# The convolved input projection of a two-block layer stack: held weight blocks with summed halves

## The chip, the cores and the metric

One core of one Trainium2 chip runs the whole program in one launch. The metric is device time in microseconds from launch to end, the median over several executions. One further execution is profiled; its trace gives the rows below. Engines are TensorE (PE, with its weight loads PEld), VectorE (DVE), ScalarE (ACT), GpSimd (POOL) and SyncE (SP, which issues the loads).

## The reference

Two transformer-like blocks follow each other on 256 tokens of width 1024, in fp32: a gated feed-forward, a mixer with a state-space branch and an attention branch, a second feed-forward, then a second mixer with its own feed-forward and a last norm. The part that matters here is the input of the state-space branch:

```python
z, xbc, dt_raw, q, k, v, gate_logits = jnp.split(u @ w_in[l], IN_SPLITS, axis=-1)   # u: 256 x 1024
xbc = jax.nn.silu(causal_dwconv(xbc, conv_w, conv_b))     # 3072 channels, 4 taps along the tokens
xs, bm, cm = jnp.split(xbc, [SSD_D_INNER, SSD_D_INNER + SSD_GROUPS * SSD_STATE], axis=-1)
dt = jax.nn.softplus(dt_raw + dt_bias)
```

z (2048 wide) goes through silu, xs (2048) is the scan's input, bm and cm (512 each) its projections, dt its step sizes; the decay rates and their running sums follow from dt.

## The kernel before

**Products of three.** Every fp32 product of an activation x and a weight w is made of three in the fast fp32r format: high x by high w, high x by low w, low x by high w. XT holds the normed activations, transposed, 8 blocks of 128 features; for each block the 256 tokens' high parts (XTH) and behind them the low parts (XTL). Weights arrive from HBM in units of 1 MB into a ring of five slots (RAW). ScalarE copies a unit's high part into WH (`split_hi`, L499), VectorE subtracts and leaves the low part in WL (`split_lo`, L1106), which is RAW's own place. `w_lo` counts units that are ready, `w_used` units that TensorE has used; SP loads a unit when the one five back is used. Both engines split three units ahead of the one that they work on.

**The stage.** The order of units is written out by hand in the list XZ: three z halves, the step sizes dt, then the twelve x units of 256 channels in pairs, with a z half behind every pair but the first: x0 x1, x2 x3 z11, x4 x5 z20, x6 x7 z21, x8 x9 z30, x10 x11 z31. Each engine walks this list in its own queue, in order, and they meet at semaphores.

- TensorE, x unit n (`channels`, L1829 to L1831): the unit's two halves of 128 channels, each 8 feature blocks of three products (a weight block of 128x128, 256 tokens moving), both into the two halves of bank n % 2. It waits for `conv_done` of unit n - 2, which read the bank last. Ahead of the second half of x0 it turns the step sizes (`turn_step_sizes`), which waits for VectorE's sum of them. Behind units 1 to 8 it turns the previous unit's result (`turn_x`, L2062, four 128x128 transposes). Behind x5 it makes the running sums of the decays (L2090, L2092), behind x11 it transposes B.
- ScalarE, x unit n: first tap with bias out of PSUM into CONV, one instruction per half (L722), then `split_hi`, then it waits for the other taps and puts silu into XSIL (L733). For a z unit it splits and, at a second half, activates two tiles (L707). For dt it copies the low half, runs three small exponentials, loads the silu table and activates the first z.
- VectorE, x unit n: three taps by two halves (L1399) added into CONV out of PSUM, `x_keep` of the previous turned unit (L1341), then `split_lo`. For a z unit only `split_lo`; behind z11 the decay rates (L1368 to L1385), a chain of small dependent instructions.

The feed-forwards use another form of the product (`block`, L1900 and L1903): high and low activations lie beside each other and move together, 512 columns, under one high weight block, and the low weight blocks follow with 256 columns. The result has two halves of 256 columns that must be added: ScalarE copies the low half out of PSUM (L545), VectorE adds (L1150). The step sizes use it too (L1851, L1854).

**Behind the stage** come the first projection unit of attention, and the scan in nine steps r, in each of which TensorE has one or two attention units beside the scan's own products (L2126 to L2144); ScalarE makes the decay matrices (L789, L792) and VectorE multiplies them (L1457).

Of the kernel before, what the change touches and what calls it, by code (L numbers as in the profile page):

```python
# [7 lines left out]
ALU = mybir.AluOpType  # L8
ACT = mybir.ActivationFunctionType
# [6 lines left out]
P = 128  # L16
D = 1024
KD = D // P
NT = 2
TOK = NT * P  # L20
# [35 lines left out]
for _n in range(6):  # L56
    XZ += [("x", 2 * _n, 0), ("x", 2 * _n + 1, 0)] + ([("z", 1 + _n // 2, _n % 2)] if _n else [])
Z_AT = {(n, h): m for m, (k, n, h) in enumerate(XZ) if k == "z"}
DT_AT = XZ.index(("dt", 0, 0))
U_QKV = U_XZ + len(XZ)  # L60
# [135 lines left out]
def program(nc, w, out):  # L196
    with ExitStack() as ctx:
# [55 lines left out]
        T1, B0 = SCR[:, 2048:2560], SCR[:, 2560:3072]  # L253

        DT_LOW, DT_SUM = B0[0:SSD_HEADS, 0:TOK], B0[0:SSD_HEADS, TOK:2 * TOK]
        SG = SCR[:, 0:512].rearrange("p (t c) -> p t c", t=NT)
# [24 lines left out]
        def head_sm(q):  # L281
# [36 lines left out]
        conv_1, conv_done, conv_silu, x_turned, x_kept = map(  # L318
            sem, ("conv_first_tap", "conv_done", "conv_silu", "x_turned", "x_kept"))
        dt_raw, z_kept, qkv_kept = map(sem, ("dt_raw", "z_kept", "qkv_kept"))  # L320
        dt_low, dt_sum, dt_turned, beside_lo = map(sem, ("dt_low_kept", "dt_sum", "dt_turned", "beside_unit_half"))
# [66 lines left out]
        def slot(c):  # L388
            return c % RING
# [97 lines left out]
        def _(act):  # L487
# [215 lines left out]
            def z_silu(n, a, b):  # L703

                for t in range(NT):
                    chunk_tile(a, b, t)
                    nc.scalar.activation(BUF2[:, t, n * 512:(n + 1) * 512], PS[z_bank(n, t)][:], ACT.Silu).then_inc(z_kept, 1)  # L707

            for m, (kind, n, h) in enumerate(XZ):
                c = U_XZ + m  # L710
                if kind == "x":

                    if n == 6:
                        act.wait_ge(cums, 1)
                        nc.scalar.activation(CUMT[:], PS[3][0:2 * SSD_HEADS, P:2 * P], ACT.Copy).then_inc(cum_kept, 1)
                    act.wait_ge(w_used, c + 1)
                    if n:
                        act.wait_ge(conv_silu, n)
                    for f in range(2):
                        j = 2 * n + f  # L720
                        tap = GC["conv_w"] + 3 * XBC_TILES + j
                        ins = nc.scalar.activation(CONV[:, f * TOK:(f + 1) * TOK],  # L722
                                                   PS[n % 2][:, f * TOK:(f + 1) * TOK], ACT.Identity,
                                                   scale=COLS[:, tap:tap + 1],
                                                   bias=COLS[:, GC["conv_b"] + j:GC["conv_b"] + j + 1])
                    ins.then_inc(conv_1, 1)
                    split_hi()
                    act.wait_ge(conv_done, n + 1)
                    if n < 8:
# [363 lines left out]
        def _(dve):  # L1093
# [245 lines left out]
            def x_keep(m):  # L1339
# [3 lines left out]
                    PS[6 + m % 2][:].rearrange("p (f t c) -> p f t c", f=2, t=NT)).then_inc(x_kept, 1)  # L1343

            def step_sizes(c):

# [40 lines left out]
            for m, (kind, n, h) in enumerate(XZ):  # L1387
# [4 lines left out]
                if kind == "x":  # L1392

                    dve.wait_ge(conv_1, n + 1)
                    for back in (1, 2, 3):
                        for f in range(2):
                            j = GC["conv_w"] + (CONV_K - 1 - back) * XBC_TILES + 2 * n + f
                            dst = CONV[:, f * TOK + back:(f + 1) * TOK]
                            ins = stt(dst, PS[n % 2][:, f * TOK:(f + 1) * TOK - back], COLS[:, j:j + 1], dst,  # L1399
                                      ALU.mult, ALU.add)  # L1400
# [4 lines left out]
                        if back < 3:  # L1405
                            own.wait()
                    if 1 <= n <= 8:
                        x_keep(n - 1)
                split_lo()
# [325 lines left out]
        def _(pe):  # L1735
# [142 lines left out]
            def rows(c, first, last, banks=0, half=0, by_tile=None, tile_free=None):  # L1878
# [11 lines left out]
                ins.then_inc(w_used, 1)  # L1890

            def ffn(f, u0, then=None):
                n0 = FF_STEPS * f

                def block(c, b, bank):

                    pe.wait_ge(w_lo, c + 1)
                    blocks = [slice(k * 256 + b * P, k * 256 + (b + 1) * P) for k in range(KD)]
                    for k, ws in enumerate(blocks):
                        mm(PS[bank], WH[:, slot(c), ws], XT[:, k, :, :].rearrange("p u t -> p (u t)"), start=k == 0,  # L1900
                           stop=False)
                    for k, ws in enumerate(blocks):
                        ins = mm(PS[bank][:, TOK:2 * TOK], WL[:, slot(c), ws], XTH[:, k, :], start=False, stop=k == KD - 1)  # L1903
                    return ins

# [150 lines left out]
            def turn_x(n):  # L2056
                pe.wait_ge(conv_silu, n + 1)
                if n >= 2:
                    pe.wait_ge(x_kept, n - 1)
# [5 lines left out]
            for m, (kind, n, h) in enumerate(XZ):  # L2065
                c = U_XZ + m
                if kind == "x":

                    if n > 1:
                        pe.wait_ge(conv_done, n - 1)  # L2070
                    channels(c, n % 2, None if n else turn_step_sizes)
                    if n == 2:
                        pe.wait_ge(dt_raw, 1)
                    if 1 <= n <= 8:
                        turn_x(n - 1)
# [24 lines left out]
            def qkv(u):  # L2100
                n = u - U_QKV
                if n < 8:
                    if n == 0:
                        pe.wait_ge(conv_done, 11)
                    elif n == 1:
                        pe.wait_ge(z_kept, 8)
                    else:
                        pe.wait_ge(qkv_kept, n - 1)
# [372 lines left out]
```

## Time and profile before

| | us |
|---|---|
| median of 3 runs | 1107.3 (1106.27 to 1107.94) |
| span of the profiled execution, first to last instruction | 1105.2 |
| TensorE busy in that span | 1096.5 (99%) |
| VectorE / ScalarE busy | 771.5 (70%) / 618.9 (56%) |
| x units, second half of x0 to z31 (on TensorE) | 217.91 to 311.29 |

The span belongs to one execution; a run's time also holds what lies around the span. Engine times overlap. A matmul's end is modelled, and matmuls overlap their neighbours, so the step from one start to the next is the price of one. Microseconds in a timeline count from the span's start; a row with x6 is six instructions that follow each other.

### The profile page before, as it was taken

Reading aid. Unit: us, or ns where it says so; the run is one execution under the profiler, and the core shown is the slowest. Engines: PE = TensorE matmul, PEld = TensorE weight load, DVE = VectorE, ACT = ScalarE, POOL = GpSimd, SP = SyncE. Lnnn points to the kernel's source line nnn. Section 1 sums busy time; section 2 is a strip of 40 time slices with the busy share of each in tenths; the row PEclk is TensorE's granted clock in tenths of the full one; section 3 lists DMA queues with packets and bytes.
Section 4 is the critical chain, followed back from the end, with each engine's and each line's share of the span. In section 5 each row is a group of like instructions: output and inputs, shape, how many; then the busy total and the mean of one; then the engine's idle time right before and its main releaser. Section 6 shows DMA issues by size and latency. Waiting matters only on the chain.

```text
span 1105.2 us, 14814 instructions
## 1 busy us (share of the span) xinstructions
PE 1096.5 (99%) x6052; PEld 936.5 (85%) x6052; DVE 771.5 (70%) x903; ACT 618.9 (56%) x884; POOL 37.4 (3%) x67
## 2 busy tenths in 40 slices
PE   9999999999999999999999999999999999999997
PEld 7888888899999987788878888888978788888886
DVE  5866766687767778868768666675785667776665
ACT  7544445564577756665455444456776636444443
POOL 0000000000001100000000000000021100000000
PEclk9999999999999999999999999999999999999999
DMA  9755654755666545345565665645644445655550
GB/s 332 237 191 190 190 191 157 233 178 186 187 188 197 178 147 210 125 154 198 168 210 194 191 190 190 191 153 181 196 148 134 171 152 191 191 190 190 190 190 39
DMA packets 131667, 202.27 MB, mean 183 GB/s; under 512 B 5088, under 2 KB 98272, under 8 KB 131344
## 3 DMA queue, kind: packets, MB, share of 16 engines
q1 hardware_dynamic: 127776, 189.63, 53.0%
q0 software_dynamic: 2672, 10.65, 2.8%
q10 hardware_dynamic: 1152, 1.05, 0.3%
q8 instruction: 48, 0.79, 0.3%
q14 instruction: 19, 0.16, 0.0%
HBM read 200.24 MB, written 1.08 MB: 182 GB/s over the span
## 4 chain that ended last, share of the span: by engine, by line
PE 97%; DMA 1%; DVE 1%; ACT 0%; ACTq 0%; issue 0%; DVEq 0%
PE TOP L1900 20%; PE ACC L1829 14%; PE ACC L1831 14%; PE ACC L1830 14%; PE TOP L1903 10%; PE TOP L1829 5%; PE TOP L1831 5%; PE TOP L1830 5%; PE ACC L2144 1%; PE TOP L1745 1%; PE TOP L2333 1%; PE TOP L2318 1%; DMA RAW<-in_ffn_w_up 1%; DMA RAW<-in_w_in 1%; PE TOP L1969 0%; PE TOP L1767 0%
## 5 line engine op out<-in xcount | busy, mean ns | idle before, releaser
L1106 DVE TENSOR_TENSOR WL<-RAW,WH 128x2048 fp32r<-128x2048 f32 (+3 forms) x177 | 400.0, 2263 | 109.2 <-ACT WH L499 108.8
L499 ACT ACTIVATE WH<-RAW 128x2048 fp32r<-128x2048 f32 (+1 forms) x179 | 337.5, 1890 | 66.9 <-DMA RAW<-in_ffn_w_gate 29.0
L1900 PE MATMUL TOP<-XT,WH 128*128 128x512 f32 x960 | 239.9, 392 | 0.0
L1900 PEld LDWEIGHTS TOP<-XT,WH 128*128 128x128 f32 x960 | 174.3, 189 | 32.4
L1829 PE MATMUL ACC<-WH,KTH 128*128 128x512 f32 (+1 forms) x452 | 178.6, 395 | 0.0
L1830 PE MATMUL ACC<-WL,KTH 128*128 128x512 f32 (+1 forms) x452 | 175.6, 389 | 0.0
L1831 PE MATMUL ACC<-WH,KTL 128*128 128x512 f32 (+1 forms) x452 | 175.6, 389 | 0.0
L1903 PEld LDWEIGHTS TOP<-XT,WL 128*128 128x128 f32 x960 | 131.0, 190 | 9.4
L1903 PE MATMUL TOP<-XT,WL 128*128 128x256 f32 x960 | 133.9, 282 | 0.0
L545 ACT ACTIVATE SCR<-TOP 128x512 f32<-128x512 f32 x60 | 35.8, 597 | 164.0 <-PE TOP L1903 164.0
L1831 PEld LDWEIGHTS ACC<-WH,KTL 128*128 128x128 f32 x452 | 84.8, 188 | 17.9
L1829 PEld LDWEIGHTS ACC<-WH,KTH 128*128 128x128 f32 x452 | 85.0, 188 | 17.1 <-DVE KTL L1275 0.7
L1830 PEld LDWEIGHTS ACC<-WL,KTH 128*128 128x128 f32 x452 | 85.1, 188 | 15.3
L1150 DVE TENSOR_TENSOR SCR<-TOP,SCR 128x512 f32<-128x512 f32 x60 | 41.4, 690 | 76.4 <-ACT SCR L545 76.4
L1829 PE MATMUL TOP<-WH,XT 128*128 128x512 f32 (+3 forms) x190 | 75.0, 395 | 0.8 <-DVE WL L1314 0.8
L1831 PE MATMUL TOP<-WH,XT 128*128 128x512 f32 (+3 forms) x190 | 73.1, 385 | 0.0
L1830 PE MATMUL TOP<-WL,XT 128*128 128x512 f32 (+3 forms) x190 | 73.0, 384 | 0.0
L1829 PE MATMUL ACC<-XT,WH 128*128 128x256 f32 x208 | 59.3, 285 | 0.0
L1831 PE MATMUL ACC<-XT,WL 128*128 128x256 f32 x208 | 58.8, 283 | 0.0
L1830 PE MATMUL ACC<-XT,WH 128*128 128x256 f32 x208 | 58.8, 283 | 0.0
L1829 PE MATMUL ACC<-WH,XT 128*128 128x512 f32 x140 | 56.8, 406 | 0.1
L1831 PE MATMUL ACC<-WH,XT 128*128 128x512 f32 x140 | 54.8, 391 | 0.0
(312 smaller groups left out, 1453.7 us busy)
## 6 DMA issues: line engine op xcount, KB each, us to landing
RAW<-in_w_in SPq DMA_DIRECT2D x50, 1024.0 KB, 5.1
RAW<-in_ffn_w_down SPq DMA_DIRECT2D x22, 1024.0 KB, 4.9
RAW<-in_ffn_w_gate SPq DMA_DIRECT2D x20, 1024.0 KB, 5.3
RAW<-in_ffn_w_up SPq DMA_DIRECT2D x20, 1024.0 KB, 5.4
RAW<-in_w_down SPq DMA_DIRECT2D x11, 1024.0 KB, 4.9
RAW<-in_w_gate SPq DMA_DIRECT2D x10, 1024.0 KB, 5.3
RAW<-in_w_up SPq DMA_DIRECT2D x10, 1024.0 KB, 5.4
RAW<-in_ssd_w_branch SPq DMA_DIRECT2D x8, 1024.0 KB, 5.0
```

What stands on the lines that cost most here:

```text
L499: nc.scalar.activation(WH[:, s, 0:n], RAW[:, s, 0:n], ACT.Copy).then_inc(w_hi, 1)
L545: nc.scalar.activation(LOW[n], TOP[:, bank:bank + 2, TOK:2 * TOK], ACT.Copy).then_inc(low_kept, 1)
L1106: tt(WL[:, s, 0:n], RAW[:, s, 0:n], WH[:, s, 0:n].bitcast(F32), ALU.subtract).then_inc(w_lo, 1)
L1150: tt(by_block(dst), TOP[:, bank:bank + 2, 0:TOK], LOW[n], ALU.add).then_inc((gate_sum, up_sum)[n], 1)
L1745: ins = nc.tensor.transpose(PS[6 + q][:, k * P:(k + 1) * P], XN[:, t, j * P:(j + 1) * P], IDENT)
L1829: mm(ps, stat_hi, mov_hi, start=first, stop=False)
L1830: mm(ps, stat_hi, mov_lo, start=False, stop=False)
L1831: return mm(ps, stat_lo, mov_hi, start=False, stop=last)
L1900: mm(PS[bank], WH[:, slot(c), ws], XT[:, k, :, :].rearrange("p u t -> p (u t)"), start=k == 0, stop=False)
L1903: ins = mm(PS[bank][:, TOK:2 * TOK], WL[:, slot(c), ws], XTH[:, k, :], start=False, stop=k == KD - 1)
L2144: ins = mm(PS[3][:, e * SSD_P:(e + 1) * SSD_P], DECAY[n % 2][:, e, :], XDT[:, e * SSD_P:(e + 1) * SSD_P], start=True, stop=True)
L2318: ins = nc.tensor.transpose(PS[5][:, b * P:(b + 1) * P], SC[q % 2][:, b * P:(b + 1) * P], IDENT)
```

## The change

The x units take the feed-forward's form. Half f of every unit goes to bank f: high and low tokens move together under held high weight blocks. ScalarE copies the low 256 columns into XLOW, VectorE adds them to the high 256 columns into XSUM, and all four taps read XSUM, in SBUF. Both buffers hold one unit. A block on TensorE waits until the previous unit's sum of the same half is made; a sum waits until the previous unit's convolution is done. For an even unit both copies and sums are at the head of its turn; for an odd unit the first half's are at the end of the turn of the even unit before it. The turns of units 0, 2, 4 and 6 stay behind the following unit; those of 1, 3, 5 and 7 move between the halves of the unit two later, and VectorE keeps two turned units at a time, in the turns of odd units.

```diff
+        XLOW, XSUM = XDEC, T1
...
                     chunk_tile(a, b, t)
                     nc.scalar.activation(BUF2[:, t, n * 512:(n + 1) * 512], PS[z_bank(n, t)][:], ACT.Silu).then_inc(z_kept, 1)
 
+            def x_low_part(n, f):
+
+                act.wait_ge(w_used, U_XZ + X_AT[n] + 1) if f else act.wait_ge(x_block, n + 1)
+                if n:
+                    act.wait_ge(x_sums, 2 * n + f - 1)
+                nc.scalar.activation(XLOW[:, f * TOK:(f + 1) * TOK], PS[f][:, TOK:2 * TOK], ACT.Copy).then_inc(x_low, 1)
+
             for m, (kind, n, h) in enumerate(XZ):
                 c = U_XZ + m
                 if kind == "x":
...
                     if n == 6:
                         act.wait_ge(cums, 1)
                         nc.scalar.activation(CUMT[:], PS[3][0:2 * SSD_HEADS, P:2 * P], ACT.Copy).then_inc(cum_kept, 1)
-                    act.wait_ge(w_used, c + 1)
+                    if n % 2 == 0:
+                        x_low_part(n, 0)
+                    x_low_part(n, 1)
+                    act.wait_ge(x_sums, 2 * n + 2)
                     if n:
                         act.wait_ge(conv_silu, n)
                     for f in range(2):
                         j = 2 * n + f
                         tap = GC["conv_w"] + 3 * XBC_TILES + j
                         ins = nc.scalar.activation(CONV[:, f * TOK:(f + 1) * TOK],
-                                                   PS[n % 2][:, f * TOK:(f + 1) * TOK], ACT.Identity,
+                                                   XSUM[:, f * TOK:(f + 1) * TOK], ACT.Identity,
                                                    scale=COLS[:, tap:tap + 1],
                                                    bias=COLS[:, GC["conv_b"] + j:GC["conv_b"] + j + 1])
                     ins.then_inc(conv_1, 1)
                     split_hi()
+                    if n % 2 == 0:
+                        x_low_part(n + 1, 0)
                     act.wait_ge(conv_done, n + 1)
                     if n < 8:
 
...
                     BUF1[:, :, m * 256:(m + 1) * 256].rearrange("p t (f c) -> p f t c", f=2),
                     PS[6 + m % 2][:].rearrange("p (f t c) -> p f t c", f=2, t=NT)).then_inc(x_kept, 1)
 
+            def x_sum(n, f):
+
+                dve.wait_ge(x_low, 2 * n + f + 1)
+                if n:
+                    dve.wait_ge(conv_done, n)
+                tt(XSUM[:, f * TOK:(f + 1) * TOK], PS[f][:, 0:TOK], XLOW[:, f * TOK:(f + 1) * TOK], ALU.add).then_inc(x_sums, 1)
+
             def step_sizes(c):
 
                 dve.wait_ge(dt_low, 1)
...
                     continue
                 if kind == "x":
 
+                    if n % 2 == 0:
+                        x_sum(n, 0)
+                    x_sum(n, 1)
                     dve.wait_ge(conv_1, n + 1)
                     for back in (1, 2, 3):
                         for f in range(2):
                             j = GC["conv_w"] + (CONV_K - 1 - back) * XBC_TILES + 2 * n + f
                             dst = CONV[:, f * TOK + back:(f + 1) * TOK]
-                            ins = stt(dst, PS[n % 2][:, f * TOK:(f + 1) * TOK - back], COLS[:, j:j + 1], dst,
+                            ins = stt(dst, XSUM[:, f * TOK:(f + 1) * TOK - back], COLS[:, j:j + 1], dst,
                                       ALU.mult, ALU.add)
                             if back == 3 and f == 1:
                                 ins.then_inc(conv_done, 1)
...
                                 own.inc(ins)
                         if back < 3:
                             own.wait()
-                    if 1 <= n <= 8:
-                        x_keep(n - 1)
+                    if 1 <= n <= 9 and n % 2:
+                        if n > 1:
+                            x_keep(n - 2)
+                        if n < 9:
+                            x_keep(n - 1)
+                    if n % 2 == 0:
+                        x_sum(n + 1, 0)
                 split_lo()
                 if (kind, n, h) == ("z", 1, 1):
                     decay_rates()
...
                     ins = rows_part(c, [(k, t) for k in range(2) for t in range(NT)], first, last, banks, half)
                 ins.then_inc(w_used, 1)
 
+            def held_block(c, b, bank):
+
+                blocks = [slice(k * 256 + b * P, k * 256 + (b + 1) * P) for k in range(KD)]
+                for k, ws in enumerate(blocks):
+                    mm(PS[bank], WH[:, slot(c), ws], XT[:, k, :, :].rearrange("p u t -> p (u t)"), start=k == 0,
+                       stop=False)
+                for k, ws in enumerate(blocks):
+                    ins = mm(PS[bank][:, TOK:2 * TOK], WL[:, slot(c), ws], XTH[:, k, :], start=False, stop=k == KD - 1)
+                return ins
+
             def ffn(f, u0, then=None):
                 n0 = FF_STEPS * f
 
                 def block(c, b, bank):
 
                     pe.wait_ge(w_lo, c + 1)
-                    blocks = [slice(k * 256 + b * P, k * 256 + (b + 1) * P) for k in range(KD)]
-                    for k, ws in enumerate(blocks):
-                        mm(PS[bank], WH[:, slot(c), ws], XT[:, k, :, :].rearrange("p u t -> p (u t)"), start=k == 0,
-                           stop=False)
-                    for k, ws in enumerate(blocks):
-                        ins = mm(PS[bank][:, TOK:2 * TOK], WL[:, slot(c), ws], XTH[:, k, :], start=False, stop=k == KD - 1)
-                    return ins
+                    return held_block(c, b, bank)
 
                 def turn_hidden():
                     pe.wait_ge(h_ready, 2 * f + 2)
...
 
             def turn_x(n):
                 pe.wait_ge(conv_silu, n + 1)
+                if n == 1:
+                    pe.wait_ge(dt_raw, 1)
                 if n >= 2:
                     pe.wait_ge(x_kept, n - 1)
                 for f in range(2):
...
                 c = U_XZ + m
                 if kind == "x":
 
-                    if n > 1:
-                        pe.wait_ge(conv_done, n - 1)
-                    channels(c, n % 2, None if n else turn_step_sizes)
-                    if n == 2:
-                        pe.wait_ge(dt_raw, 1)
-                    if 1 <= n <= 8:
+                    pe.wait_ge(w_lo, c + 1)
+                    for f in range(2):
+                        if f and n == 0:
+                            turn_step_sizes()
+                        if f and n % 2 and 3 <= n <= 9:
+                            turn_x(n - 2)
+                        if n:
+                            pe.wait_ge(x_sums, 2 * n + f - 1)
+                        held_block(c, f, f).then_inc(w_used if f else x_block, 1)
+                    if n % 2 and n < 9:
                         turn_x(n - 1)
                 elif kind == "dt":
                     step_sizes(c)
...
                 n = u - U_QKV
                 if n < 8:
                     if n == 0:
-                        pe.wait_ge(conv_done, 11)
+                        pe.wait_ge(x_sums, 23)
                     elif n == 1:
                         pe.wait_ge(z_kept, 8)
                     else:
```

## Rows read from the trace of the kernel before

**Rows 1.** Windows: busy us and instructions by engine, granted clock (1.00 is full), DMA.

```profile
218.00:317.00 99.00, 99.00 (x720) 93.95 (x721) 78.41 (x119) 54.00 (x63) 2.18 (x4) 1.00 0.58 183
...
330.00:1100.00 770.00, 768.70 (x4118) 648.25 (x4118) 539.17 (x632) 435.62 (x665) 31.74 (x55) 1.00 0.54 174
...
1100.00:1106.00 6.00, 0.00 (x0) 0.00 (x0) 1.67 (x6) 1.75 (x7) 0.03 (x1) 0.72 0.23 87
```

**Rows 2.** Timeline of TensorE in the stage: start, duration, line, out<-in, count.

```profile
217.91 0.39 PE L1829 MATMUL ACC<-XT,WH 128*128 128x256 f32 x1
...
239.03 0.60 PE L2062 MATMUL TOP<-TAB,SCR 128*128 128x128 f32 x4
...
239.38 0.48 PE L1829 MATMUL ACC<-WH,XT 128*128 128x512 f32 x1
...
244.93 0.28 PE L1829 MATMUL ACC<-XT,WH 128*128 128x256 f32 x1
...
257.30 0.98 PE L2090 MATMUL ACC<-DT,TAB 128*128 128x32 f32 x8
...
258.57 0.50 PE L1829 MATMUL TOP<-WH,XT 128*128 128x512 f32 x1
...
311.29 0.47 PE L1829 MATMUL TOP<-WH,XT 128*128 128x512 f32 x1
```

**Rows 3.** Timeline of ScalarE: x0's first taps, x3's first taps and silu.

```profile
221.77 1.03 ACT L722 ACTIVATE SCR<-ACC,COLS 128x256 f32<-128x256 f32 x2
...
239.23 1.02 ACT L722 ACTIVATE SCR<-ACC,COLS 128x256 f32<-128x256 f32 x2 [1.78 <-PE ACC L1831]
...
243.00 0.63 ACT L733 ACTIVATE SCR<-SCR 128x512 f32<-128x512 f32 x1 [0.94 <-DVE SCR L1399]
```

**Rows 4.** Timeline of VectorE from x3's taps to x4's.

```profile
240.28 2.69 DVE L1399 SCALAR_TENSOR_TENSOR SCR<-ACC,COLS,SCR 128x255 f32<-128x255 f32 x6 [0.71 <-ACT SCR L722]
...
242.89 0.68 DVE L1341 COPY BUF<-TOP 128x512 f32<-128x512 f32 x1
...
243.48 4.48 DVE L1106 TENSOR_TENSOR WL<-RAW,WH 128x2048 fp32r<-128x2048 f32 x2
...
247.88 0.19 DVE L1368 TENSOR_SCALAR DT<-DT 128x64 f32<-128x64 f32 x1
...
252.24 2.68 DVE L1399 SCALAR_TENSOR_TENSOR SCR<-ACC,COLS,SCR 128x255 f32<-128x255 f32 x6
```

**Rows 5.** Timeline of TensorE in the first feed-forward, two blocks' starts.

```profile
60.22 2.00 PE L1900 MATMUL TOP<-XT,WH 128*128 128x512 f32 x8
...
63.01 2.00 PE L1900 MATMUL TOP<-XT,WH 128*128 128x512 f32 x8
```

**Rows 6.** Groups by shape: count, busy us, mean ns, idle before.

```profile
L870 ACT ACTIVATE KTH<-TOP 128x256 fp32r<-128x256 f32 x8 | 3.0, 376 | 5.3 <-PE TOP L2333 5.3
...
L1681 DVE TENSOR_TENSOR KTL<-TOP,KTH 128x256 fp32r<-128x256 f32 x8 | 3.4, 420 | 3.4 <-ACT KTH L870 3.4
...
L1399 DVE SCALAR_TENSOR_TENSOR SCR<-ACC,COLS,SCR 128x255 f32<-128x255 f32 x24 | 10.5, 478 | 18.8 <-ACT SCR L722 18.8
...
L1504 DVE SCALAR_TENSOR_TENSOR SCR<-SCR,SM 128x256 f32<-128x256 f32 x8 | 3.8, 478 | 0.0
...
L1630 DVE COPY SCR<-BUF 128x512 f32<-128x512 f32 x1 | 0.4, 418 | 0.0
...
L1150 DVE TENSOR_TENSOR SCR<-TOP,SCR 128x512 f32<-128x512 f32 x60 | 41.4, 690 | 76.4 <-ACT SCR L545 76.4
```

**Rows 7.** Timelines of ScalarE, VectorE, TensorE at the scan's first step.

```profile
317.06 0.60 ACT L707 ACTIVATE BUF<-TOP 128x512 f32<-128x512 f32 x1 [1.03 <-PE TOP L1831]
...
328.63 1.23 DVE L1457 TENSOR_TENSOR SCR<-SCR,CBM 128x1024 f32<-128x1024 f32 x1
...
329.91 2.00 PE L2144 MATMUL ACC<-SCAN,SCR 128*128 128x64 f32 x16
```

**Rows 8.** DMA issues: count, KB each, median us to landing.

```profile
RAW<-in_w_in SPq DMA_DIRECT2D x50, 1024.0 KB, 5.1
```

More of the change, by code:

```diff
@@ L58 @@
 Z_AT = {(n, h): m for m, (k, n, h) in enumerate(XZ) if k == "z"}
+X_AT = {n: m for m, (k, n, h) in enumerate(XZ) if k == "x"}
 DT_AT = XZ.index(("dt", 0, 0))
@@ L319, in program @@
             sem, ("conv_first_tap", "conv_done", "conv_silu", "x_turned", "x_kept"))
+        x_block, x_low, x_sums = map(sem, ("x_first_block", "x_low_kept", "x_sums"))
         dt_raw, z_kept, qkv_kept = map(sem, ("dt_raw", "z_kept", "qkv_kept"))
```

## The prediction, made before the changed kernel had run

> **What bounds the kernel now.** I read the windows first. From 218 to 317 us, the stretch in which the twelve x units and four z units run, TensorE is busy for 99.00 of 99.00 us at a granted clock of 1.00, the 2.4 GHz level, while VectorE works 78 us and ScalarE 54 [rows 1]. So what TensorE is made to do there, and any wait that it is given, goes straight into the time. The timeline of TensorE splits this stretch [rows 2]: from the second half of x0 (217.91) to the start of z31 (311.29) pass 93.38 us. In it lie nine transposing groups of 0.35 (239.03 to 239.38; eight turns and that of B), four z halves of 5.55 (239.38 to 244.93), the running sums at 1.27 (257.30 to 258.57), together 26.6, and 23 half units: (93.38 - 26.6) / 23 = 2.90 us each. Next I read the queues of ScalarE and VectorE, because the change gives TensorE new things to wait for from them [rows 3, 4].
>
> **What held weights save.** The new block is the feed-forward block: eight 512-column products under high weights, eight 256-column ones under low weights. There a block starts at 60.22 and the next at 63.01 [rows 5]: 2.79 us. The gain is 0.11 per half unit, 23 x 0.113 = 2.6 us. The first block of x0 gives nothing: the turning of the step sizes behind it waits for their sum, which no edit brings earlier. The moved turns are as many as before, at 0.35 each; turn 1's added wait for dt_raw is met in x0's turn already.
>
> **What is added, and its price.** 24 low-half copies on ScalarE: 0.376 each, from the copy of this very shape out of PSUM. 24 sums on VectorE: 0.42, from the subtraction of this shape [rows 6]. The taps now read SBUF. VectorE's multiply-add takes 478 ns for 255 columns out of PSUM and 478 ns for 256 out of SBUF [rows 6], so I keep six taps at 2.69 us, the next independent instruction 2.61 after the first [rows 4]. ScalarE's pair of first taps keeps 1.02 [rows 3]. Unknown: the SBUF form with column scalars does not occur here. At best it would gain what copies gain, (681 - 418) / 2 = 131 ns per tap [rows 4, 6]; at worst the sums cost the 690 ns of a 512-column sum [rows 6]. I take the rows of equal shape.
>
> The Trainium skill, on the page "VectorE: DVE Perf Modes", section "The TRN2 errata", gives a smaller fixed part for a VectorE operand in SBUF than in PSUM, 58 against 120 cycles. By it each tap would cost 65 ns less and the sum below would end about 1.6 us lower, near 1112.3, as an estimate from that page. The two rows at 478 ns speak against it.
>
> **The new waits.** Before, unit n wrote one of two banks and TensorE waited only for the convolution two units back. Now half f of every unit writes bank f, so block (n, 0) waits for sum (n-1, 0), and all of TensorE's work is queued behind. For an odd unit this sum is early. For an even unit n, sum (n, 0) stands in VectorE's queue behind everything of unit n-1: its sum, its taps, the kept turns and one or two low-part splits, and behind TensorE's unit n-1 only through ScalarE. I walk it with the rows: a hop between engines 0.03 to 0.04 (239.23 + 1.02 to 240.28), ScalarE seeing a finished block 0.20 after TensorE's next start (239.03, 239.23), a split 2.20 (two from 243.48 to 247.88), a kept turn 0.59 (242.89 to 243.48), the decay rates 4.36 (247.88 to 252.24) [rows 2, 3, 4].
>
> *First wait, block (1, 0).* ScalarE's queue has two z activations first and reaches x0 at 221.77 [rows 3]; low copy to 222.15, sum (0, 0) from 222.19 to 222.61, TensorE starts at 222.65. Its block (0, 1) ran 217.91 to 220.70. Wait 1.95.
>
> *VectorE from there.* Sum (0, 1) to 222.95; first taps to 224.00; taps from 224.03; sum (1, 0) at 226.76; split from 227.10; sum (1, 1) 229.30 to 229.72; first taps to 230.77; taps from 230.80; kept turn 233.41; split 234.00; sum (2, 0) 236.2 to 236.60. TensorE: blocks (1, 0), (1, 1), turn, (2, 0), (2, 1) end at 234.16, block (3, 0) starts at 236.64. *Second wait 2.48.*
>
> *On.* Sum (2, 1) 236.94; taps of x2 from 238.02; sum (3, 0) 240.75; split; sum (3, 1) 243.29; taps of x3 from 244.79; two kept turns, two splits from 248.57; decay rates from 252.97; sum (4, 0) 257.33 to 257.75. TensorE: (3, 0), turn, (3, 1), turn, z11, (4, 0), (4, 1) end at 254.05; block (5, 0) starts at 257.79. *Third wait 3.74.* Before, the decay rates were free: VectorE ran them while TensorE did z11 and x4, and nothing of TensorE stood behind them.
>
> *Later pairs.* x5 carries the 1.27 of the running sums, and sum (6, 0) is there by 274.5 against 276.5. From the end of block (6, 1) VectorE's way to sum (8, 0) is 17.5 us and TensorE's own work 17.4 (four blocks, two turns, one z): wait 0.14. At x9 only one turn is kept, so there is no wait at x11.
>
> Waits 1.95 + 2.48 + 3.74 + 0.14 = 8.3; less 2.6 is 5.7: z31 starts at 317.0 instead of 311.29.
>
> *The scan's first step.* Before, ScalarE's chain from the end of z31 (second z activation 317.06, then split, tables, decay exponentials) ends in VectorE's product at 328.63, done 329.86, and TensorE's use of it starts at 329.91 with no idle ahead [rows 7]: no slack. The z activation came 5.77 after z31 began. Now the last convolution is later: sum (11, 1) stands behind a split, its taps end at 322.7, the silu of 0.63 [rows 3] at 323.3, the second z activation starts at 323.74, 6.73 after z31 began (317.01). The chain is 0.96 later, about 0.9 after what little overlap there was. Sum: +6.6 us.
>
> Nothing comes from the loads: SP issues a unit's load when the unit five back is used, ScalarE splits three ahead, so two units, over 11 us, cover a load of 5.1 [rows 8]. Nor is the loss given back: from 330 to 1100 us TensorE is idle for 1.3 of 770 us [rows 1]. The profiled span, 1105.2, would become 1111.8; the median of the runs shown is 2.1 above the span, so the forecast is 1107.3 + 6.6 = 1113.9 us.
>
> **Rivals.**
> *Clock falls in a wait.* In the tail, after TensorE's last product, the granted clock averages 0.72 over 1100 to 1106 [rows 1], so idleness brings it to the 1.2 GHz level. The third wait, 3.7 us, is shorter than that tail. If it falls there, the next block takes up to twice 2.79: +2.8, 1116.7. The page "TensorE: Matmul & The Clock Gate" of the Trainium skill, Part 1, says the same of an idle array: the throttled state is the default and only activity lifts it. Against it: the waits are short and follow dense work. 0.2.
>
> *Taps out of SBUF at twice the rate (other side).* If a tap took 0.239 instead of 0.478, 24 taps ahead of sum (4, 0) would give 5.7 of the 6.2 us of the second and third wait, and the later waits would go: 1.95 + 0.5 - 2.6 = -0.2, 1107.1. It decides from about 0.34 per tap down (+2.2). For: a 512-column copy takes 418 out of SBUF and 681 out of PSUM [rows 4, 6]. Against: the same operation in SBUF at 478 [rows 6]. 0.06.
>
> *Sums never late.* If VectorE's order does not hold TensorE, only the saving is left: 1107.3 - 2.6 = 1104.7. It would need the stretch from sum (0, 0) to (4, 0), 35 us on VectorE, in the 29 us of TensorE's work. 0.04.
>
> *Sums dear.* At 0.69 per sum nine of them lie ahead of block (5, 0): +2.4; then each later pair gets a wait of its own (+1.4) and the scan 0.8: 1118.5. 0.08.
>
> *Held weights give nothing.* If blocks keep 2.90: +2.6, 1116.5. Against: the 2.79 of the same code. 0.03.
>
> **How the numbers follow.** The forecast, with prices near the rows, has 0.59. The range 1109.7 to 1118.5 runs from taps at the copy's gain (four chains x 0.79 = 3.1 off the second and third wait, and the scan's 0.9 and the 0.14 gone: 1109.7) to dear sums; only the 0.10 of the other side lies out, and a remainder at its edges. About 0.2% (2.2 us) is what a measurement of this kernel can tell from no change. Slower takes the forecast, the clock, dear sums and no saving, 0.90; same the fast taps, 0.06; faster 0.04.
>
> **What would show it.** In the profile after: blocks at 2.79; idle TensorE of about 2, 2.5 and 3.7 us ahead of the first products of x1, x3 and x5, each released by VectorE's sum into SCR, and hardly any at x7 and x9; SBUF taps at 478 ns; VectorE running x0 to x5 with only the first taps' gaps; TensorE waiting about 1 us at the scan's first step; granted clock 1.00 in the block after 257.8. I am wrong if VectorE reaches sum (2, 0) before TensorE ends block (2, 1), or if the clock falls.

## The result, and the profile of the changed kernel

The changed kernel takes 1118.73 us (median of four executions, 1117.13 to 1120.04), the kernel before 1107.55 on the same chip: a ratio of 1.0103, 95% interval 1.0091 to 1.0115, or +11.2 us. The direction is the forecast's; the size is not: +6.6 was forecast, and the time lies 0.2 above the range. The profiled execution has a span of 1117.0 (1118.87 in all), 11.8 above the 1105.2 of before, so it shows the loss in full.

The windows come first: length, busy time of TensorE, its weight loads, VectorE, ScalarE and GpSimd, then the granted clock and the DMA. They answer to [rows 1].

```profile
223.00:226.00 3.00, 3.00 (x12) 2.55 (x11) 2.09 (x5) 2.61 (x3) 0.00 (x0) 0.63 0.80 281
226.00:230.00 4.00, 4.00 (x23) 3.59 (x23) 3.17 (x4) 1.00 (x3) 0.00 (x0) 0.85 0.00 0
...
258.00:262.00 4.00, 2.65 (x6) 2.15 (x7) 2.67 (x10) 2.43 (x3) 0.00 (x0) 0.50 0.53 204
262.00:266.00 4.00, 4.00 (x19) 3.62 (x18) 2.10 (x6) 1.48 (x3) 0.00 (x0) 0.66 0.00 0
266.00:320.00 54.00, 53.75 (x294) 46.34 (x292) 41.86 (x60) 31.21 (x41) 1.12 (x2) 1.00 0.59 182
341.00:1112.00 771.00, 769.49 (x4120) 648.35 (x4118) 539.94 (x634) 436.51 (x666) 31.83 (x55) 1.00 0.53 174
1112.00:1117.00 5.00, 0.00 (x0) 0.00 (x0) 1.47 (x5) 1.55 (x5) 0.00 (x0) 0.77 0.28 105
```

Two things are new. From 258 to 262 TensorE is busy for 2.65 of 4.00 us, and the granted clock, 1.00 all through this stage before, is 0.63 from 223 to 226 and 0.50, the 1.2 GHz level, from 258 to 262. From 341 on nothing differs: 1.5 of 771 us idle, against 1.3 of 770, and the tail, without products, is at 0.77 (0.72 before).

The list of waits says what TensorE waits for between 200 and 345 us: in all, how often, and the longest.

```profile
PE ACC L1926 <- DVE SCR L1365: 7.8, 4, 3.7
PE ACC L2166 <- DVE CBM L1483: 1.1, 1, 1.1
```

Four waits are for VectorE's sums and one is for the scan's product; one more, of 0.2, is ahead of the step sizes' turn. TensorE's timeline has them in place (start, duration, what is done, idle ahead and its releaser); it answers to [rows 2].

```profile
217.63 2.12 PE L1926 MATMUL ACC<-XT,WH 128*128 128x512 f32 x8
...
222.49 2.65 PE L1926 MATMUL ACC<-XT,WH 128*128 128x512 f32 x8 [1.79 <-DVE SCR L1365]
...
226.65 2.26 PE L1926 MATMUL ACC<-XT,WH 128*128 128x512 f32 x8
...
232.94 2.00 PE L1926 MATMUL ACC<-XT,WH 128*128 128x512 f32 x8
...
237.90 2.06 PE L1926 MATMUL ACC<-XT,WH 128*128 128x512 f32 x8 [2.00 <-DVE SCR L1365]
...
252.66 2.00 PE L1926 MATMUL ACC<-XT,WH 128*128 128x512 f32 x8
...
259.35 3.75 PE L1926 MATMUL ACC<-XT,WH 128*128 128x512 f32 x8 [3.74 <-DVE SCR L1365]
...
264.60 0.67 PE L2098 MATMUL TOP<-TAB,SCR 128*128 128x128 f32 x4
```

The rows begin the blocks (0, 1), (1, 0), (1, 1), (2, 1), (3, 0), (4, 1) and (5, 0); the last is the turn behind (5, 0). A wait is the step from one start to the next less a block of 2.79: 4.86 - 2.79 = 2.07 ahead of (1, 0), 4.96 - 2.79 = 2.17 ahead of (3, 0), 6.69 - 2.79 = 3.90 ahead of (5, 0). The blocks behind two of these waits are longer than any block of before: (1, 0) lasts from 222.49 to 226.65, 4.16, and (5, 0) from 259.35 to 264.60, 5.25. Block (3, 0), behind a wait of the same length as the first, takes 240.75 - 237.90 = 2.85.

Further on the blocks show what holding the weights gives:

```profile
275.20 1.98 PE L1926 MATMUL ACC<-XT,WH 128*128 128x512 f32 x8
...
283.55 0.60 PE L2098 MATMUL TOP<-TAB,SCR 128*128 128x128 f32 x4
283.91 2.10 PE L1926 MATMUL ACC<-XT,WH 128*128 128x512 f32 x8
...
286.79 0.60 PE L2098 MATMUL TOP<-TAB,SCR 128*128 128x128 f32 x4
```

Three blocks take 8.35 and the one behind a turn 2.88: 2.81 on the mean, against 2.90 before [rows 2].

VectorE's timeline answers to [rows 4]: the sums (0, 0) and (0, 1), the taps of x0 and x1, the kept turn, the split, the sums (2, 0) and (2, 1), the first of the decay rates and the sum (4, 0).

```profile
221.92 0.76 DVE L1365 TENSOR_TENSOR SCR<-ACC,SCAN 128x256 f32<-128x256 f32 x2 [0.74 <-ACT SCAN L717]
223.84 2.71 DVE L1424 SCALAR_TENSOR_TENSOR SCR<-SCR,COLS 128x255 f32<-128x255 f32 x6 [1.17 <-ACT SCR L735]
...
231.91 2.70 DVE L1424 SCALAR_TENSOR_TENSOR SCR<-SCR,COLS 128x255 f32<-128x255 f32 x6 [1.17 <-ACT SCR L735]
234.53 0.69 DVE L1356 COPY BUF<-TOP 128x512 f32<-128x512 f32 x1
235.13 2.28 DVE L1121 TENSOR_TENSOR WL<-RAW,WH 128x2048 fp32r<-128x2048 f32 x1
237.33 0.75 DVE L1365 TENSOR_TENSOR SCR<-ACC,SCAN 128x256 f32<-128x256 f32 x2
...
254.42 0.19 DVE L1390 TENSOR_SCALAR DT<-DT 128x64 f32<-128x64 f32 x1
...
258.78 0.76 DVE L1365 TENSOR_TENSOR SCR<-ACC,SCAN 128x256 f32<-128x256 f32 x2
```

TensorE's starts at 222.49, 237.90 and 259.35 lie just behind the sums that begin at 221.92, 237.33 and 258.78. The prices by shape (busy us, mean ns, idle ahead) answer to [rows 6]:

```profile
L735 ACT ACTIVATE SCR<-SCR,COLS 128x256 f32<-128x256 f32 x24 | 13.1, 595 | 13.0 <-DVE SCR L1365 13.0
...
L1424 DVE SCALAR_TENSOR_TENSOR SCR<-SCR,COLS 128x255 f32<-128x255 f32 x24 | 10.5, 481 | 14.0 <-ACT SCR L735 14.0
...
L1365 DVE TENSOR_TENSOR SCR<-ACC,SCAN 128x256 f32<-128x256 f32 x24 | 9.9, 422 | 8.7 <-ACT SCAN L717 8.3
...
L717 ACT ACTIVATE SCAN<-ACC 128x256 f32<-128x256 f32 x24 | 9.0, 382 | 25.1 <-PE ACC L1929 25.1
```

And the scan's first step, from z31's first product to TensorE's use of the decayed product, answers to [rows 7]:

```profile
321.76 0.48 PE L1859 MATMUL TOP<-WH,XT 128*128 128x512 f32 x1
...
340.28 0.49 PE L2166 MATMUL ACC<-XN 128*128 128x128 f32 x2 [1.08 <-DVE CBM L1483]
...
341.56 2.00 PE L2184 MATMUL ACC<-SCAN,SCR 128*128 128x64 f32 x16
```

From 321.76 to 341.56 pass 19.80 us, against 18.62 before (311.29 to 329.91).

### The profile page after: what moved, and what is told of

It reads as the page before. It is cut to its first block, busy times and chain, and to the rows that moved or that the text cites. A ratio compares the mean times of both kernels' runs of the same rounds, so it can differ in the third digit from the quotient of the medians.

```text
span 1117.0 us, 14522 instructions
## 1 busy us (share of the span) xinstructions
PE 1099.0 (98%) x5860; PEld 929.7 (83%) x5860; DVE 781.1 (70%) x927; ACT 628.2 (56%) x908; POOL 37.5 (3%) x67
## 3 DMA queue, kind: packets, MB, share of 16 engines
HBM read 200.24 MB, written 1.08 MB: 180 GB/s over the span
## 4 chain that ended last, share of the span: by engine, by line
PE 90%; DVE 5%; ACT 2%; issue 1%; DMA 1%; SPq 0%; DVEq 0%; ACTq 0%
PE TOP L1926 20%; PE ACC L1859 12%; PE ACC L1861 12%; PE ACC L1860 12%; PE TOP L1929 10%; PE TOP L1859 5%; PE TOP L1861 4%; PE TOP L1860 4%; PE ACC L1926 2%; DVE WL L1121 2%; DVE SCR L1424 2%; PE ACC L2184 1%; PE ACC L1929 1%; PE TOP L1775 1%; PE TOP L2373 1%
## 5 line engine op out<-in xcount | busy, mean ns | idle before, releaser
L1926 PE MATMUL ACC<-XT,WH 128*128 128x512 f32 x192 | 51.3, 411 | 7.8 <-DVE SCR L1365 7.8
L1860 PE MATMUL ACC<-WL,XT 128*128 128x512 f32 x140 | 54.5, 389 | 0.0
L1926 PEld LDWEIGHTS ACC<-XT,WH 128*128 128x128 f32 x192 | 36.2, 197 | 15.4 <-issue 5.9
```

The lines of the kernel that those rows point to most:

```text
L1860: mm(ps, stat_hi, mov_lo, start=False, stop=False)
```

## The experiments

The theory after the result: VectorE's queue makes TensorE wait at the three places of the forecast, and in those waits the granted clock falls, which costs about as much again as one of them. The rivals: that the sums' load on VectorE or ScalarE costs in some other way, and that a wait costs only its length. Differences below are between medians, each to the kernel before measured beside it (1106.9 to 1107.1).

**Fill the waits.** In the changed kernel TensorE makes 8, 9 and 15 products into a bank that nobody reads, ahead of x1, x3 and x5. Nothing of the computation is left out.

```diff
+                        if f == 0 and n in FILL:
+                            fill(c, *FILL[n])
                         if n:
                             pe.wait_ge(x_sums, 2 * n + f - 1)
```

> The changed kernel with TensorE kept busy in its three long waits: ahead of the waits of x1, x3 and x5 it runs 8, 9 and 15 extra 512-column products (0.23 us each) into a bank that nothing reads. Theory A (the waits are real, and the granted clock falls in them): blocks (1,0), (1,1) and (5,0), which took 4.16, 3.06 and 5.25 us, take 2.79 to 2.88, the mean granted clock goes from 0.994 to 0.998 or more, about 3.9 us come back: near 1114.8. Rival B (the slow blocks have another cause, such as sharing of a buffer): the products fill idle time only, the blocks stay slow, 1118.7. Rival C (the extra products are themselves in the way): slower than 1118.7.

Measured: 1115.83, ratio 1.0081 (1.0067 to 1.0094), +8.9. TensorE now idles 0.8 in all for the sums. The timeline at block (5, 0) and the turn behind it:

```profile
257.92 2.11 PE L1926 MATMUL ACC<-XT,WH 128*128 128x512 f32 x8 [0.23 <-DVE SCR L1365]
...
260.81 0.60 PE L2108 MATMUL TOP<-TAB,SCR 128*128 128x128 f32 x4
```

The block takes 2.89 where it took 5.25, though it still starts when the sum lets it. The profiled spans differ by 1117.0 - 1113.1 = 3.9, the medians' distances to before by 2.3. So the empty wait itself costs, beyond its length.

**The same wait in the kernel before, empty and filled.** No sum, no held weight: TensorE only waits for the decay rates in the middle of x4. In the second run 15 products go ahead of the wait, as in the diff; in the first there are none.

```diff
-                    channels(c, n % 2, None if n else turn_step_sizes)
+                    def held_up():
...
+                        for _ in range(15):
+                            mm(PS[7], WH[:, slot(c), 0:P], XT[:, 0, :, :].rearrange("p u t -> p (u t)"), start=True,
+                               stop=True)
+                        pe.wait_ge(a_ok, 1)
...
+                    channels(c, n % 2, held_up if n == 4 else None if n else turn_step_sizes)
```

> The kernel before, with one thing added: ahead of the second half of x4 TensorE waits for the decay rates, which VectorE has ready about 3.95 us after that half would begin. No sum, no held weight, nothing of the change. If a wait costs only its length (the step as the prediction priced it), about +3.9 over before. If the granted clock falls in such a wait (the theory now held), the blocks behind it take up to 2.5 more, as block (5,0) did: +5.5 to +6.5 over before, with one or two blocks of 4 to 5 us behind the wait, and a granted clock near 0.5 there.

> The same wait in the kernel before, with 15 products of 0.23 us (into a bank that nothing reads then) ahead of it, which fill 3.5 of its 3.95 us. Both theories: about +3.9 to +4.1 over before, and blocks of 2.8 behind it. What tells them apart is its distance to the same wait left empty: 0 if a wait costs only its length, 1.5 to 2.5 if the clock falls in the empty one.

Measured: empty 1112.53, ratio 1.0051 (1.0039 to 1.0064), +5.5; filled 1111.09, ratio 1.0037 (1.0025 to 1.0050), +4.1. The windows of the wait and of the 5 us behind it, empty:

```profile
248.00:252.00 4.00, 0.27 (x3) 0.06 (x1) 3.55 (x16) 0.00 (x0) 0.00 (x0) 0.92 0.53 184
252.00:257.00 5.00, 4.92 (x23) 4.92 (x24) 0.42 (x4) 0.00 (x0) 0.00 (x0) 0.50 0.01 3
```

and filled:

```profile
248.00:252.00 4.00, 4.00 (x24) 3.51 (x23) 3.66 (x11) 0.00 (x0) 0.00 (x0) 1.00 0.76 252
252.00:257.00 5.00, 4.61 (x36) 4.15 (x36) 1.30 (x7) 0.76 (x2) 0.00 (x0) 1.00 0.00 0
```

In the empty run 4.92 us of TensorE's work hold 23 products at a clock of 0.50; in the filled one 4.61 us hold 36 at 1.00. This is the clearest pair of the study: the same wait, with and without work in it, and 1.4 us between the medians, just under the 1.5 to 2.5 expected (2.3 for the half unit in the profiles: 252.08 to 257.37, against 253.06 to 256.04).

The filled profile stands 1.0 us later than the empty one long before this wait. At the program's start, in work that no edit here touches, TensorE waited 2.05 us for VectorE's first split, and the granted clock fell behind it:

```profile
8.00:12.00 4.00, 4.00 (x14) 3.14 (x15) 2.37 (x5) 1.94 (x7) 0.00 (x0) 0.60 1.08 372
```

In the profile of the kernel before, the waits at this place are 0.23 and 0.54 and the clock is 1.00. So a low mean clock does not by itself say that the clock fell in the stage; only a profile does.

**The decay rates in VectorE's gaps.** Their 17 operations go where VectorE waits for the first taps of x0 to x3, in place of one piece ahead of sum (4, 0).

```diff
                     x_sum(n, 1)
+                    for _ in range((3, 4, 5, 5)[n] if n < 4 else 0):
+                        next(decay)
                     dve.wait_ge(conv_1, n + 1)
...
-                if (kind, n, h) == ("z", 1, 1):
-                    decay_rates()
```

> The changed kernel with the 17 small instructions of the decay rates dealt out, 3, 4, 5 and 5, into VectorE's 1.17 us idle gaps of x0 to x3, between the second sum and the taps, instead of the 4.4 us in one piece behind z11. Theory A (the third wait is VectorE's queue, and the clock falls in it): sum (4,0) comes 4.4 us earlier, the wait ahead of x5 (3.9 us) goes, block (5,0) takes 2.79 instead of 5.25, together about 6.4: 1112.4. Rival B (TensorE waits for the chain through ScalarE, not for what stands ahead in VectorE's queue): the wait stays, 1118.7. Rival D (the wait goes but something else comes due): between, 1114 to 1116.

Measured: 1112.62, ratio 1.0055 (1.0042 to 1.0069), +5.7: 5.5 less than the change, for a wait of 3.9, and nearest to the 1112.4 of theory A. The list of waits has three left for sums, the longest 2.6:

```profile
PE ACC L1931 <- DVE SCR L1365: 4.6, 3, 2.6
```

No block is slow in this profile, at 1111.21 and a mean clock of 0.999: block (1, 0) takes 2.86 behind an idle 1.80, as long as the changed kernel's 1.79. The other four executions stand at 0.997 and take 1112.55 to 1113.96, so the same kernel costs 1.3 to 2.8 us more at the lower mean clock. That the clock fell in the waits for the sums there is likely, but without a profile of these four it is not shown.

**The first sum ahead of x0's other work.** Low copies and sum (0, 0) go ahead of ScalarE's z activations and VectorE's split.

```diff
+                dve.wait_ge(lam_dot, 1)
+                x_sum(0, 0)
                 split_lo()
...
+                    x_low_part(0, 1)
                     z_silu(0, U_XZ, U_XZ + 1)
```

> The changed kernel with ScalarE's two low copies of x0 ahead of the exponentials, the table load and the z activations as soon as the blocks are there, and VectorE's sum (0,0) ahead of its split. The first wait (2.1 us) and the slow clock behind it (1.6 us) go. Theory A (from x0 to x5 VectorE's chain sets the time, so that what TensorE saves at x1 it waits longer at x3): block (3,0) starts only about 2.0 us earlier than its 237.9, the second wait grows, total about 1116.7. Rival E (each wait costs by itself): 3.7 us come back, 1115.0.

Measured: 1117.85, ratio 1.0097 (1.0084 to 1.0111), +10.9. The first wait is gone, but the second idles 3.24 instead of 2.00, and the clock now falls there:

```profile
236.95 3.59 PE L1931 MATMUL ACC<-XT,WH 128*128 128x512 f32 x8 [3.24 <-DVE SCR L1368]
...
241.33 0.60 PE L2103 MATMUL TOP<-TAB,SCR 128*128 128x128 f32 x4
```

Block (3, 0) takes 4.38, where it took 2.85. It starts 18.41 us after (0, 1), 20.27 in the changed kernel: 1.86 won, near theory A's 2.0, and 1.5 given back by the block, so the time lies 1.2 above theory A's 1116.7. A wait taken out ahead of another is not won while VectorE's chain between them sets the later one.

**The turns back in their old places.**

```diff
-                        if f and n % 2 and 3 <= n <= 9:
-                            turn_x(n - 2)
...
-                    if n % 2 and n < 9:
+                    if 1 <= n <= 8:
                         turn_x(n - 1)
```

> The changed kernel with the moved turns undone: each unit's turn directly behind the following unit, one kept turn in each of VectorE's turns. Theory A (the moved turns matter little; two of them would lie in the waits ahead of x3 and x5 and cost nothing there, but sums (2,0) and (4,0) come when they came): 0.4 to 0.8 us faster, near 1118.2. Rival F (the move was needed: a turn behind its unit waits for the silu): slower by a microsecond or more.

Measured: 1116.20, ratio 1.0082 (1.0068 to 1.0095), +9.3: 1.9 less than the change, more than expected. Two turns now lie in the waits, the scan waits 0.5 instead of 1.1, and in the profiled execution the clock falls in the first wait alone. Blocks (1, 0) and (5, 0), each with the row that follows:

```profile
222.07 2.98 PE L1923 MATMUL ACC<-XT,WH 128*128 128x512 f32 x8 [1.81 <-DVE SCR L1365]
...
226.49 2.02 PE L1923 MATMUL ACC<-XT,WH 128*128 128x512 f32 x8
...
258.70 2.08 PE L1923 MATMUL ACC<-XT,WH 128*128 128x512 f32 x8 [3.48 <-DVE SCR L1365]
...
261.57 2.00 PE L1923 MATMUL ACC<-XT,WH 128*128 128x512 f32 x8
```

Block (1, 0) takes 4.42 behind an idle 1.81, and (5, 0) takes 2.87 behind an idle 3.48. Length alone does not say where the clock falls.

**The last high part ahead of z31's activation.**

```diff
-                    if (n, h) != (3, 1):
-                        split_hi()
+                    split_hi()
```

> The changed kernel with one edit: ScalarE's last high part goes ahead of z31's activation instead of behind it. The wait of 1.08 in the scan's first step should go: 0.9 to 1.1 below the changed kernel, so +10.1 to +10.3 over before. If something else is as late as that split, the step keeps 0.5 or more of the wait, and the time stays within 0.5 of the changed kernel.

Measured: 1118.03, ratio 1.0099 (1.0085 to 1.0113), +11.0. The scan's wait falls from 1.08 to 0.6, not to nothing: the second expectation is the nearer one. VectorE's last split (329.22, 2.74) and its two copies behind it are now the late ones.

**Everything late moved at once.** The decay rates, the first sum, the sums (n+1, 0) of odd n ahead of a split, the last high part, and the turns back.

```diff
+                elif kind == "z" and XZ[m - 1][0] == "x" and XZ[m - 1][1] < 11:
+                    x_sum(XZ[m - 1][1] + 1, 0)
                 split_lo()
```

> The changed kernel with every late step moved and none taken out: the decay rates' operations in VectorE's gaps, the first sum ahead of x0, the sums (n+1,0) of odd n ahead of the last split before them, turns back in their old places, the last split ahead of z31's activation. If queue places alone make the change slow, the waits shrink to some 0.3 + 0.7 + 0 + 0.2 and the held weights' 2.6 shows: about 1 us faster than before (-0.2 to -1.6). If something else in the change costs (held weights give nothing, or the sums' load on VectorE), it stays at +1 or above.

Measured: 1109.19, ratio 1.0020 (1.0010 to 1.0029), +2.2: a miss, though 9 of the 11.2 are gone. No sum is late any more, but

```profile
PE TOP L2102 <- ACT SCR L749: 2.6, 4, 1.2
PE ACC L2168 <- DVE CBM L1487: 0.8, 1, 0.8
```

four turns wait for ScalarE's silu, since the convolution of a unit now ends later behind its last block.

**The same with the turns at the changed kernel's places.** The edit is the turns' alone.

> The kernel with every late step moved, but with the turns at the changed kernel's places (half of them half a unit later). Moved back, they waited 2.6 in four places for ScalarE's silu of the block just ended. If the later places are worth what they hide once the sums are on time, 2.3 to 2.6 less than with the turns moved back: 1106.6 to 1106.9, 0.1 to 0.4 below the kernel before. If a turn half a unit later only hands the wait to the next block's sums, no better than 1108.5.

Measured: 1108.61, ratio 1.0014 (1.0005 to 1.0023), +1.6. The expected 2.3 is a miss: the turns wait 1.2 instead of 2.6, and one sum is late again by 1.1. The wait was handed on.

**And VectorE's two copies ahead of its last split.**

```diff
+                if m == len(XZ) - 1:
+                    dve.wait_ge(x_turned, 9)
+                    nc.vector.tensor_copy(B0, PS[6][:]).then_inc(x_kept, 1)
+                    dve.wait_ge(cums, 1)
+                    nc.vector.tensor_copy(CUM, PS[3][:, 0:64]).then_inc(cum_cols, 1)
                 split_lo()
```

> As the run with the turns later, and VectorE copies the turned rows and the running sums ahead of its last split instead of behind it. That split waits for ScalarE anyway, so the copies cost nothing; the scan's first step, which still waits 0.8 for VectorE, should lose that wait: 0.6 to 0.9 less than the run without it, about 1106.0, 0.8 to 1.2 below the kernel before. If VectorE's queue in the scan is late for another reason, the wait stays and the two are equal.

Measured: 1107.66, ratio 1.0008 (0.9999 to 1.0017), +0.6, the best version with the change in it and no different from the kernel before. The scan's wait is gone, and the time is 0.95 less than without this edit, where 0.6 to 0.9 was expected; the expected 1106.0 is missed, as it stood on the run with the turns later. What is left:

```profile
PE TOP L2106 <- ACT SCR L749: 1.2, 2, 0.8
PE ACC L1934 <- DVE SCR L1365: 1.1, 1, 1.1
```

From start to start, beyond blocks and turns, these cost 0.52, 1.29 and 0.94, together 2.75; from (0, 1) to z31 pass 94.44 us, 1.06 more than the 93.38 of before [rows 2]. So the held weights still give some 1.7 here, and the waits take more.

**Both sums ahead of the split in the first four units.**

```diff
                     if n % 2 == 0 or n == 1:
                         x_sum(n + 1, 0)
+                    if n < 3:
+                        x_sum(n + 1, 1)
```

> The run before this one with one more move: in the first four units, which have no gate unit between them, VectorE makes both sums of the next block pair ahead of its split instead of one on either side of it, and keeps the turned rows behind them. There VectorE's loop of one unit (two sums, split, six taps, a copy: some 6.6) is longer than TensorE's (5.9), and 0.6 to 0.7 of it was idle. If that idle time is what still holds TensorE up, its waits shrink from 2.3 to 0.5 to 1.0 and the time is 1.2 to 1.8 less than without the move: 105.9 to 106.5 over a thousand, 0.6 to 1.1 below the kernel before. If the loop's work alone sets the pace, under 0.4 less.

Measured: 1108.87, ratio 1.0017 (1.0008 to 1.0026), +1.8: a miss, 1.2 worse. VectorE's timeline shows the taps of x0, the sum (1, 1), and the taps of x1 and x2:

```profile
222.67 2.71 DVE L1432 SCALAR_TENSOR_TENSOR SCR<-SCR,COLS 128x255 f32<-128x255 f32 x6 [0.29 <-ACT SCR L736]
...
226.35 0.42 DVE L1365 TENSOR_TENSOR SCR<-ACC,SCAN 128x256 f32<-128x256 f32 x1 [0.44 <-ACT SCAN L717]
...
229.89 2.70 DVE L1432 SCALAR_TENSOR_TENSOR SCR<-SCR,COLS 128x255 f32<-128x255 f32 x6
...
237.99 2.70 DVE L1432 SCALAR_TENSOR_TENSOR SCR<-SCR,COLS 128x255 f32<-128x255 f32 x6
```

The taps follow each other by 7.22 and 8.10 us (7.01 and 7.41 without this edit), while TensorE's work for a unit is 5.9. VectorE idles 0.44 for a low copy, and the decay rates, which lay in a gap, are now on its path. TensorE pays for it in the second of its waits for a silu, 1.9 where it was 0.8:

```profile
PE TOP L2109 <- ACT SCR L749: 2.3, 2, 1.9
```

In this profile the clock falls behind that wait as well, to 0.66 from 241 to 246. It does not explain the 1.2 between the medians: seven of the ten other executions stand at a mean clock of 0.999, from 1108.48 to 1109.11, so it is the wait, 1.1 longer, that explains most of it. In these four units, with no z half between them, VectorE's loop has become the bound, and none of the orders tried changes that. Whether it goes when another engine takes part of VectorE's work was not tried.

## Why the prediction fell short, step by step

*Held weights save 2.6.* Right in kind, 0.5 too large. The forecast set the mean block of before, 2.90, turns' after-effect included, against a feed-forward block of 2.79 that has no turn ahead of it. A block behind a turn keeps 2.88: 2.81 on the mean, 23 x 0.09 = 2.1.

*The prices.* Low copy 382 ns (376 forecast), sum 422 (420), tap 481 (478): all as taken. The 65 ns per tap that "The TRN2 errata" of the Trainium skill's page "VectorE: DVE Perf Modes" would have given do not show. ScalarE's pair of first taps rose from 1.02 to 1.10. That section of the Trainium skill's page counts 52 cycles more for a ScalarE operand in SBUF than in PSUM, and the trace agrees in sign. So the rival with fast taps fell, and the one with dear sums too.

*First, second and third wait.* 1.95, 2.48 and 3.74 were forecast; 2.07, 2.17 and 3.90 came, at the blocks named and behind the sums named. The second would be longer if the first had not also delayed TensorE by slow blocks: with no fall, in the run with the decay rates moved, it is 236.65 - 231.12 - 2.79 = 2.74. The later waits came to 0.42 for 0.14. Together 8.56 against 8.31.

*The clock in the waits: the step that failed.* The forecast priced each wait at its length and looked for "granted clock 1.00 in the block after 257.8"; a fall it named as a sign of being wrong. It gave the fall a chance of 0.2, in the third wait alone, at +2.8. The trace has it behind two waits: blocks (1, 0) and (1, 1) take 1.37 and 0.27 more than 2.79, block (5, 0) and its turn 2.46 and 0.08 more, 4.2 in all. The argument against it, that the waits are short and follow dense work, was no evidence: the rows of before hold no wait in dense work at all, only the tail, and the longest wait behind the first product in its whole list of waits is 0.54 us. The filled waits show the cause: with the same sums and only 0.8 of idle time for them, the profiled span is 3.9 shorter and the medians 2.3. The empty and the filled wait in the kernel before show it apart from the change. On the Trainium skill's page "TensorE: Matmul & The Clock Gate", "HAM oscillation — how this bites in real kernels" tells of a kernel whose products stop in every round for a transfer, and start each next round throttled. The trace agrees, for a wait on another engine: the clock is 0.50 from 252 to 257 in the empty run.

*The scan's first step.* 0.9 forecast, 1.18 measured, 1.08 of it idle. The cause is the late end of ScalarE's and VectorE's queues, as said, but it is more than the chain from z31's activation: with ScalarE's last high part moved ahead of that activation, half of the wait stayed, and only VectorE's copies ahead of its split took the rest.

The profiled execution adds up: waits 8.56, clock 4.18 and scan 1.18, less 2.07 for the held weights, make 11.85, against 11.8 between the spans. (Left out are 0.28 that this execution was ahead of before at 217.63, and 0.2 lost within and behind the stage.) The forecast had 8.3 + 0 + 0.9 - 2.6 = 6.6. Without the clock the measured terms make 7.67: the other three sizes were all a little off in the same direction, 1.1 together. On the medians filling the waits gave back 2.3 and not the profiles' 3.9, as the filled run's profile is the fastest of its four executions. The clock's part is not the same in every execution: the four of the changed kernel have mean clocks of 0.994, 0.998, 0.994 and 0.994 with 1118.87, 1117.13, 1120.04 and 1118.59 us.

Open: what decides in which wait the clock falls. Idle times of 2.00, 2.58 and 3.48 passed without it in profiled executions, and 1.79 and 1.81 brought it, while 1.80 ahead of the same block passed. Open too is 1 us of the run with filled waits: its profiled execution, 1114.87 at a mean clock of 0.999, is where the expectation was, and the three others, at 0.998 and 0.999, lie 0.9 to 1.7 above, without a profile of them. The waits at the program's start, which differ between executions, are one candidate.

## What to carry to other kernels

When an edit makes the bounding engine wait in the midst of dense work, price the wait at its length plus, where the clock falls, the slow work behind it (here up to 2.5 us for one block), and compare it with a run in which idle products fill it before judging the edit by its own merits. A saving on the bounding engine is only worth taking if the engine that gets the added work has room in the same stretch: here VectorE's loop of 7 us per unit against TensorE's 5.9 turned 2.1 us of saving into waits that none of the orders tried removed. Where a chain on another engine sets two waits, taking out the first one lengthens the second, as here from 2.00 to 3.24.

## What the runs showed of the hardware that was not expected

The granted clock of TensorE fell to 0.50 in a wait of 3.8 us in dense work and stayed there for the next half unit (252 to 257 us of the run with the empty wait), and it fell in idle times as short as 1.8 us, ahead of block (1, 0), but not in each: 1.79 and 1.81 brought it, 1.80 in another run did not. It also fell to 0.60 at the start of one program, from 8 to 12 us behind a wait of 2.05. Executions of the kernel with the decay rates moved took 1111.21 at a mean clock of 0.999 and 1112.55 to 1113.96 at 0.997. Moving ScalarE's operand from PSUM to SBUF made its pair of 256-column activations 0.07 to 0.08 us longer, and VectorE's taps stayed at 481 against 478 ns.
